# Constant matmuls as fills: 47 ahead of eight items of TensorE's list and 15 in the second norm of a hybrid decoder step

## The chip, the cores and the metric

The kernel runs on all eight cores of one Trainium2 chip. Each core computes 64 of the 512 prompt tokens and one of the eight sample sequences (8 tokens), 72 rows in all, and there is no exchange between the cores. The metric is the device time in microseconds of the slowest core; the smaller the better.

## The reference

One layer of a decoder, run once on a prompt of 512 tokens and once on 8 x 8 new tokens that follow 4096 cached positions (32 pages of 128). Cut to what matters here:

```python
def _layer(x, mods, lw, attend, conv_prefix, h0, chunk, lam_init):
    sh1, sc1, ga1, sh2, sc2, ga2 = mods            # silu(c) @ w_ada + b_ada, in six parts
    h = _rmsnorm(x, g_mix) * (1 + sc1) + sh1       # D_MODEL = 1024
    q, k, v, z, xbc, dt_raw = jnp.split(h @ w_in, SPLITS, axis=-1)
    ...
    att = _diff_combine(attend(q, k, v), ...)      # differential softmax attention, 4 heads
    xbc_act, conv_state = _causal_conv(xbc, conv_prefix, conv_w, conv_b)
    ssd, h_T = _ssd_branch(xbc_act, z, dt_raw, h0, ...)   # Mamba-2 scan, 8 heads
    x = x + ga1 * (jnp.concatenate([att, ssd], axis=-1) @ w_out)
    h2 = _rmsnorm(x, g_ffn) * (1 + sc2) + sh2      # the second norm
    u = jax.nn.relu(h2 @ w_up)                     # 1024 -> 4096
    return x + ga2 * ((u * u) @ w_down), ...
```

All data is float32. The result is normed once more with `g_final`. New keys, values, convolution rows and states are returned as well.

## The kernel before, in words

Every engine walks one hand-written list of items, `MIDDLE + MIXERS`, and then `TAIL`; each engine does its own part of an item, in the order of the list, and waits on semaphores (`S("name")`) for what others must have done. TensorE's part is one long loop over the list (from L572).

**Weights.** 72 slots of 1 MB (8 x 128 rows by 256 columns) are loaded in the order of use by SP's DMA queue (`ring_sem`, `arrived`), each into a place that TensorE has freed (`used`). Dense products are made in three fp32r matmuls for one f32 product (`three`): ScalarE copies the slot to a rounded high part (`split_high`, L310), and VectorE (DVE) subtracts it for the low part (`split_low`, L320). For five slots, `BY_POOL`, GpSimd (POOL) does this, among them out 1, out 2, up 0 and up 1. `parts` waits for the low part.

**Order of TensorE, around the change.** First the sums of squares (L492, L493), then the modulation columns ada 0 to 7 (L473, 2 stationary columns each) with small transposing products (L505). Then the list: `dt` (L527, L528, 8 stationary columns), whose matmuls for f wait for `h_low` f + 1, the low part of the first norm's row block f; x 0, ada 8, 9, x 1, own q, mod 4, ada 10, turn_q (L606), **x 2**, ada 11, K 0 and so on. `K` n (L645) are the scores against four key pages, which POOL gathers by page table (L439), in bank 5; ScalarE copies them to `sc` and counts `s_sb`. ... own C, mod 7, ada 16, K 4, **ada 17**, own z, turn_c, mod 8, ada 18, k 0 ... ScalarE's order there is: split_high of own z's slots, own C's copy, mod 7's, K 4's.

In the second half `pv` n transposes the exponentials (L662) and multiplies the value pages of group n - 1 (L556), again gathered by POOL; `att` n, `att_t`, `att_v` (L678, L688, L697) are the prompt's attention; `tok`, `seg`, `state`, `y` the scan (L711, L713, L721, L725, L734, L743, L747). ... tok 4, **pv 5**, att_v 0, ..., pv 8, pv 9, **o** (L754, waits for DVE's `o_sb`), **mix 1** (L563, transposes of the SSD rows, waits for `mix_ready`), **out_s 0**, mix 0 (transposes of the attention rows, waits for `mix_ready` 2), **out_s 1**, out_s 2, out_s 3. An out_s k is 12 matmuls (L535) of the second half of w_out's rows with the SSD rows; it needs `m_low` 1 only. Behind the list come the 4 x 12 matmuls of the first halves, and the state's last products (L775).

**The second norm.** DVE adds the products to the rows (`x_new`, L1380, L1381), multiplies by the gain (L1397), and after ScalarE's root makes h2 (L1407, `h2_ready`). TensorE transposes it (L563, `turn_rows`), ScalarE and DVE round it to high and low (`m_low` 4, L1127), and 32 slots of up and down follow (L535, with transposes L791).

In DVE's list the rounding of mix 1 stands ahead of the attention rows' norm (L1362 to L1371), in ScalarE's it stands ahead of the split of out 2, which POOL lowers. PSUM bank 5 holds K's and att's scores, bank 4 the ada sums, att_t and out 0.

Of the kernel before, what the change touches and what calls it, by code (L numbers as in the profile page):

```python
# [36 lines left out]
H, HD, VD = 4, 64, 128  # L37
# [12 lines left out]
IT = 256  # L50
# [12 lines left out]
K_ID, K_ONE, K_NM, K_KS2, K_KBC, K_COMB, K_JAB, K_DAB, K_DSEL = 0, 128, 256, 328, 330, 402, 466, 468, 470  # L63
# [98 lines left out]
def program(nc, a, o, scratch):  # L162
    ctx = ExitStack()
    with ctx:
        sems = {}

        def S(name):
            if name not in sems:
                sems[name] = ctx.enter_context(nc.semaphore(name))
            return sems[name]  # L170

        def sb(name, shape, dtype=F32):
            return ctx.enter_context(nc.sbuf_tensor(name, shape, dtype))

        def twin(name, shape):

            with ExitStack() as place:
                rounded = place.enter_context(nc.sbuf_tensor(name + "_r", shape, F32R))
            return sb(name, shape), rounded

        ring, ring_r = twin("ring", [P, SLOTS * SLOT])
        _, high_r = twin("high", [P, 2 * SLOT])
        arena, arena_r = twin("arena", [P, 21844])

# [9 lines left out]
        def at(off, *shape, parts=P):  # L194
            return view(arena, off, shape, parts)
# [28 lines left out]
        mix = at(A_XA, D)  # L224
# [16 lines left out]
        cst = sb("cst", [P, K_N])  # L241
# [22 lines left out]
        bk = [ctx.enter_context(nc.psum_tensor(f"bank{i}", [P, 512], F32)) for i in range(8)]  # L264
        ident, ones = cst[:, K_ID:K_ID + P], cst[:, K_ONE:K_ONE + P]
# [196 lines left out]
        def _(pe):  # L462
            mm, tr = pe.matmul, pe.transpose
# [45 lines left out]
            def pair(item):  # L509

                n = PROJ.index(item)
                if n >= 2:
                    pe.wait_ge(S(f"proj_sb{n % 2}"), n // 2)
                return bk[2 * (n % 2)], bk[2 * (n % 2) + 1]
# [45 lines left out]
            def turn_rows(bank, half):  # L560

                for f in range(4):
                    ins = tr(bank[:, f * OWN:(f + 1) * OWN], mix[0:OWN, (4 * half + f) * P:(4 * half + f + 1) * P], ident[0:OWN, 0:OWN])  # L563
                ins.then_inc(S("rows_ps"), 1)

            def out_half(k, half):
# [2 lines left out]
                return token_tile(bk[OUT_BANKS[k]][0:OWN, 0:IT], w, (mh, ml), 0, OWN,  # L569
                                  range(4 * half, 4 * half + 4), half == 1, half == 0)  # L570

            for item in MIDDLE + MIXERS:  # L572
                kind, n = item
                if kind == "own":
                    m0, m = (T - 76, 76) if n == "C" else (PRE, OWN)
                    b0, _ = pair(item)
# [114 lines left out]
                elif kind == "att_v":  # L691
# [4 lines left out]
                    for t in range(4):  # L696
                        ins = mm(bk[3][0:OWNP, n * VD:(n + 1) * VD], ptc[:, n % 2, t, :], vtk[:, t, n * VD:(n + 1) * VD],  # L697
                                 start=(t == 0), stop=(t == 3))
# [37 lines left out]
                elif kind == "y":  # L736
# [9 lines left out]
                    for h in range(SH):  # L746
                        ins = mm(bk[0][0:OWN, h * SP_:(h + 1) * SP_], lg[0:OWN, h, :], xdt[0:OWN, h * SP_:(h + 1) * SP_],  # L747
                                 start=True, stop=True)
# [23 lines left out]
            for k, (r0, m) in enumerate(((0, OWNP), (OWNP, DT))):  # L772
                for g in range(GR):
                    cols = slice(g * 256, (g + 1) * 256)
                    ins = mm(bk[2 + k][:, cols], btk[r0:r0 + m, 4, g * NS:(g + 1) * NS], xwo[r0:r0 + m, cols],  # L775
                             start=True, stop=True)
            ins.then_inc(S("add_ps"), 1)
            for half in range(2):
                pe.wait_ge(S("h2_ready"), half + 1)
                turn_rows(bk[(6, 0)[half]], half)  # L780
            pe.wait_ge(S("m_low"), 4)

            def turn_u(g):
# [757 lines left out]
```

## Time and profile before

| | us |
|---|---|
| median of 3 runs | 404.94 |
| lowest and highest | 403.94, 406.20 |
| span of the profiled execution, slowest core (core 6) | 402.8 |
| TensorE matmuls busy | 340.3 (85%) |
| TensorE weight loads busy | 275.4 (68%) |
| DVE, ScalarE, POOL busy | 234.1, 177.8, 102.5 |

The span runs from the first to the last instruction of a core; the time of a run is the whole execution of the slowest core, so it is somewhat longer than a span. Lines such as L535 are lines of the kernel. PE is TensorE's matmul, PEld its weight load, ACT is ScalarE, DVE VectorE, POOL GpSimd. PEclk is the clock that TensorE was granted: 1.00 is 2.4 GHz, 0.50 is 1.2 GHz. A plain f32 matmul appears as two records, an fp32r one as one; some records are missing from a trace.

### The profile page before, as it was taken

The page shows a single profiled execution, that of the slowest core. Times are in us where ns is not written, and L with a number is a line of the kernel's source. Part 1 is how long each engine was busy: PE and PEld are TensorE (multiplying, and loading weights), DVE is VectorE, ACT ScalarE, POOL GpSimd, SP SyncE. Part 2 cuts the span into 40 slices and gives each one's busy share as a digit, 9 for nine tenths or more (in the row PEclk, how much of TensorE's full clock was granted, in tenths as well). Part 3 has the DMA queues.
Part 4 walks back from the last instruction along what each step waited for, and adds up shares of the span by engine and source line. Part 5 has one row for each costly group of instructions (what it writes and reads, how often), then busy time and mean ns, then how long its engine had stood idle before and what let it go on. Part 6 is the DMA issues. An engine that isn't in the chain of part 4 may idle for free.

```text
span 402.8 us, 7495 instructions; the slowest of 8 cores (393.9 to 402.8 us)
## 1 busy us (share of the span) xinstructions
PE 340.3 (85%) x2830; PEld 275.4 (68%) x2830; DVE 234.1 (58%) x335; ACT 177.8 (44%) x239; POOL 102.5 (25%) x91
## 2 busy tenths in 40 slices
PE   1866599979996899999999499748529999999993
PEld 0732377777663587668888377538429999999992
DVE  2037666578676342216422612965869877877882
ACT  1413244425356334134432225050436888786651
POOL 1000575004354504532045433430811000000000
PEclk9996679989999599999999957967958999999998
DMA  7999998695988996897736951450843999999930
GB/s 186 327 336 338 317 325 211 202 306 183 308 309 269 310 336 236 255 342 228 275 107 181 282 179 55 156 210 0 264 154 114 329 309 317 334 337 338 346 142 29
DMA packets 18582, 98.49 MB, mean 245 GB/s; under 512 B 3735, under 2 KB 3996, under 8 KB 9076
## 3 DMA queue, kind: packets, MB, share of 16 engines
q1 hardware_dynamic: 12708, 79.98, 60.1%
q0 software_dynamic: 5840, 18.04, 15.4%
q8 instruction: 23, 0.38, 0.4%
q14 instruction: 11, 0.09, 0.1%
HBM read 96.87 MB, written 1.14 MB: 243 GB/s over the span
## 4 chain that ended last, share of the span: by engine, by line
PE 67%; DMA 12%; DVE 11%; issue 4%; ACT 2%; POOL 2%; SPq 1%; DVEq 0%; ACTq 0%; POOLq 0%
PE bank L535 27%; PE bank L527 11%; PE bank L528 10%; DMA ring<-in_weights 7%; PE bank L473 4%; DMA pages<-in_pages_k,idx 3%; DMA pages<-in_pages_v,idx 2%; POOL pages L439 2%; PE bank L645 2%; PE bank L477 2%; PE bank L556 2%; DVE arena L1381 1%; DVE ring_r L320 1%; PE bank L601 1%; DVE arena L1397 1%
## 5 line engine op out<-in xcount | busy, mean ns | idle before, releaser
L535 PE MATMUL bank<-high_r,arena_r 128*72 128x256 f32 (+1 forms) x352 | 68.8, 297 | 2.7 <-DVE arena_r L1127 2.6
L320 DVE TENSOR_TENSOR ring_r<-ring,high_r 128x2048 fp32r<-128x2048 f32 x21 | 52.1, 2488 | 26.1 <-ACT high_r L310 26.0
L535 PE MATMUL bank<-ring_r,arena_r 128*72 128x256 f32 (+1 forms) x224 | 65.5, 292 | 0.0
L527 PE MATMUL bank<-arena_r,high_r 128*128 128x260 f32 x224 | 60.6, 291 | 1.6 <-DVE ring_r L320 1.6
L310 ACT ACTIVATE high_r<-ring 128x2048 fp32r<-128x2048 f32 x24 | 45.7, 1910 | 34.1 <-DMA ring<-in_weights 25.5
L528 PE MATMUL bank<-arena_r,high_r 128*128 128x260 f32 x224 | 59.1, 286 | 0.0
L439 POOL DMA_INDIRECT pages<-in_pages_k,idx x32 | 38.0, 1188 | 69.3 <-PE bank L645 61.5
L535 PEld LDWEIGHTS bank<-high_r,arena_r 128*72 128x72 f32 (+1 forms) x352 | 48.8, 153 | 5.2 <-issue 5.2
L535 PE MATMUL bank<-pages_r,arena_r 128*72 128x256 f32 x288 | 51.6, 281 | 0.1
L527 PEld LDWEIGHTS bank<-arena_r,high_r 128*128 128x128 f32 x224 | 43.0, 192 | 7.7 <-issue 7.7
L439 POOL DMA_INDIRECT pages<-in_pages_v,idx x32 | 31.9, 996 | 57.2 <-PE bank L556 39.1
L817 ACT ACTIVATE arena<-bank 128x260 f32<-128x260 f32 (+8 forms) x54 | 23.7, 473 | 46.8 <-PE bank L528 19.9
L817 ACT ACTIVATE arena<-arena 128x523 f32<-128x523 f32 (+6 forms) x44 | 25.1, 583 | 40.9 <-DVE arena L1381 16.8
L528 PEld LDWEIGHTS bank<-arena_r,high_r 128*128 128x128 f32 x224 | 42.9, 192 | 0.0
L535 PEld LDWEIGHTS bank<-pages_r,arena_r 128*72 128x72 f32 x288 | 37.3, 143 | 0.4 <-issue 0.4
L535 PEld LDWEIGHTS bank<-ring_r,arena_r 128*72 128x72 f32 (+1 forms) x224 | 33.7, 151 | 0.0
L527 PE MATMUL bank<-arena_r,ring_r 128*128 128x260 f32 x112 | 31.9, 285 | 0.0
L528 PE MATMUL bank<-arena_r,ring_r 128*128 128x260 f32 x112 | 31.9, 284 | 0.0
L535 PE MATMUL bank<-arena_r 128*72 128x256 f32 x112 | 29.7, 279 | 0.0
L473 PE MATMUL bank<-ring,cT 128*2 128x256 f32 x336 | 24.0, 413 | 1.8 <-DMA ring<-in_weights 1.8
L320 POOL TENSOR_TENSOR ring_r<-ring,high_r 128x2048 fp32r<-128x2048 f32 x3 | 13.8, 4612 | 45.9 <-ACT high_r L310 45.8
L320 DVE TENSOR_TENSOR ring_r<-ring,pages_r 128x2048 fp32r<-128x2048 f32 x9 | 20.6, 2290 | 4.4 <-ACT pages_r L310 4.2
(253 smaller groups left out, 547.8 us busy)
## 6 DMA issues: line engine op xcount, KB each, us to landing
ring<-in_weights SPq DMA_DIRECT2D x56, 1024.0 KB, 13.7
arena<-in_weights SPq DMA_DIRECT2D x12, 1024.0 KB, 11.7
vtk<-in_weights SPq DMA_DIRECT2D x4, 1024.0 KB, 18.1
arena<-in_x_feat SPq DMA_DIRECT2D x2, 1040.0 KB, 9.4
arena<-in_gains SPq DMA_DIRECT2D x2, 288.0 KB
pages<-in_pages_k,idx POOLq DMA_INDIRECT x32, 9.1
pages<-in_pages_v,idx POOLq DMA_INDIRECT x32, 5.2
near<-bias_table POOLq DMA_DIRECT2D x2, 192.0 KB, 6.2
```

The lines of the kernel that those rows point to most:

```text
L310: nc.scalar.activation(out, slot(n), ACT.Copy).then_inc(S("w_high"), 1)
L320: unit.tensor_tensor(slot_r(n), slot(n), high_of(s)[0], ALU.subtract).then_inc(lowered(n)[0], 1)
L439: pool.indirect_dma_start(pages[:, g % 2, q * TP:(q + 1) * TP], None, src, bass.IndirectOffsetOnAxis(idx[:, page:page + 1], 0))\
L473: ins = mm(bk[4][r:r + 2, cols], cT[:, 2 * f:2 * f + 2], w[:, f, :], start=(f < 4), stop=(f >= 4 + biased))
L477: ins = mm(bk[4][0:2, cols], cst[0:8, K_HOT8 + 2 * c:K_HOT8 + 2 * c + 2], bada[:, cols], start=False, stop=True)
L527: mm(b0[0:m, 0:HF], w_[:, f, c0:c0 + m], x[:, f, 0:HF], start=st, stop=en)
L528: ins = mm(b1[0:m, 0:HF], w_[:, f, c0:c0 + m], x[:, f, HF:T], start=st, stop=en)
L535: ins = mm(out, x_[:, f, m0:m0 + m], w_[:, j, :], start=start and j == 0 and k == 0, stop=stop and j == len(fs) - 1 and k == 2)
L556: ins = mm(bk[6][32 * h:32 * h + 32, 0:VD], pT[0:m, g % 2, q * P + 32 * h:q * P + 32 * h + 32], v_, start=(g == 0 and q == 0), stop=(g == ...
L601: mm(bk[6][0:OWN, :], cst[:, K_KBC:K_KBC + OWN], part[:, :], start=True, stop=True).then_inc(S("mod_ps"), 1)
L645: ins = mm(bk[5][32 * h:32 * h + 32, :], qcur[:, h, :], src[:, :, h, :], start=True, stop=True)
L817: return nc.scalar.activation(out, in_, f, **kw)
```

## The change

TensorE gets matmuls of constants, the identity times the identity and the ones beside it in `cst`, that write a PSUM bank which nothing reads at that time. Their count stands in a dictionary by item; in TensorE's loop they are issued before anything of that item, its waits included. Before three items TensorE waits until the bank's last reader is done: `lam_exp`, `s_sb` 5 and `att_sb` 4. In the second norm ten stand before the wait for h2, behind a new wait for `x_new` 2, and five behind the transposes of h2. No other engine's program changes.

```diff
+            def keep_busy(count, bank):
+
+                for _ in range(count):
+                    mm(bank[:, 0:IT], ident, cst[:, K_ID:K_ID + IT], start=True, stop=True)
+
+            fillers = {("dt", 0): 8, ("x", 2): 6, ("ada", 17): 7, ("pv", 5): 5, ("o", 0): 5, ("mix", 1): 5, ("out_s", 0): 4, ("out_s", 1): 7}
             for item in MIDDLE + MIXERS:
                 kind, n = item
+                if item in fillers:
+                    if item == ("dt", 0):
+                        pe.wait_ge(S("lam_exp"), 1)
+                    if item == ("ada", 17):
+                        pe.wait_ge(S("s_sb"), 5)
+                    if item == ("pv", 5):
+                        pe.wait_ge(S("att_sb"), H)
+                    keep_busy(fillers[item], bk[5])
                 if kind == "own":
...
             ins.then_inc(S("add_ps"), 1)
+            pe.wait_ge(S("x_new"), 2)
+            keep_busy(10, bk[4])
             for half in range(2):
                 pe.wait_ge(S("h2_ready"), half + 1)
                 turn_rows(bk[(6, 0)[half]], half)
+            keep_busy(5, bk[4])
             pe.wait_ge(S("m_low"), 4)
```

## Rows read from the trace of the kernel before

**Rows 1.** Spans of the cores, with their mean granted clock.

```profile
core 0: 393.9 us, clock 0.911
...
core 4: 401.6 us, clock 0.896
```

**Rows 2.** TensorE's waits on core 6: us in total, times, longest.

```profile
PE bank L754 <- DVE o_sb L1358: 3.2, 1, 3.2
```

**Rows 3.** Windows of core 6: busy time of each engine, granted clock, DMA share, GB/s.

```profile
83.00:86.40 3.40, 3.33 (x15) 3.37 (x16) 2.35 (x9) 1.27 (x2) 0.00 (x0) 0.50 0.98 301
...
229.80:246.80 17.00, 15.44 (x109) 12.04 (x110) 3.30 (x7) 5.10 (x9) 3.79 (x4) 0.50 0.45 138
...
274.00:277.50 3.50, 3.50 (x20) 3.50 (x20) 2.40 (x2) 0.41 (x1) 0.00 (x0) 0.50 0.00 0
...
320.00:325.00 5.00, 5.00 (x47) 5.00 (x45) 3.92 (x3) 4.63 (x5) 0.00 (x0) 1.00 0.97 322
```

**Rows 4.** TensorE's timeline, core 6, sums of squares: start, us, line, tiles, [idle before].

```profile
18.43 0.60 PE L492 MATMUL bank<-arena,cst 128*128 128x260 f32 x2
18.87 0.60 PE L493 MATMUL bank<-arena,cst 128*128 128x260 f32 x2
```

**Rows 5.** The same timeline at dt's fifth block and at x 2.

```profile
50.96 0.38 PE L527 MATMUL bank<-arena_r,wdt_h 128*8 128x260 f32 x1 [3.83 <-DVE arena_r L1112]
...
83.07 0.56 PE L527 MATMUL bank<-arena_r,high_r 128*128 128x260 f32 x1 [1.58 <-DVE ring_r L320]
```

**Rows 6.** Core 6: ada 17, K 4's copy on ScalarE, and own z in the chain.

```profile
133.59 1.96 PE L473 MATMUL bank<-vtk,cT 128*2 128x256 f32 x16
...
135.01 0.59 ACT L817 ACTIVATE arena<-bank 128x512 f32<-128x512 f32 x1
...
136.50 7.84 PE bank L535 x48
```

**Rows 7.** Core 4: ada 17, and K 4's copy on ScalarE.

```profile
126.76 1.07 PE L473 MATMUL bank<-vtk,cT 128*2 128x256 f32 x16
...
129.22 0.59 ACT L817 ACTIVATE arena<-bank 128x512 f32<-128x512 f32 x1
```

**Rows 8.** TensorE's waits on core 4: us in total, times, longest.

```profile
PE bank L527 <- DVE ring_r L320: 6.5, 2, 5.3
...
PE bank L556 <- DMA pages<-in_pages_v,idx: 5.4, 1, 5.4
```

**Rows 9.** Core 4: k 0's weights in the chain, and the window of k 0's start.

```profile
122.12 15.10 DMA ring<-in_weights
...
141.90:147.70 5.80, 5.79 (x27) 5.80 (x28) 2.10 (x15) 2.37 (x6) 0.00 (x0) 0.50 1.02 342
```

**Rows 10.** TensorE's timeline, core 6: first and last of the later value page matmuls.

```profile
231.36 1.94 PE L556 MATMUL bank<-pages,arena 128*32 128x128 f32 x32 [4.21 <-DMA pages<-in_pages_v,idx]
...
259.28 0.42 PE L556 MATMUL bank<-qtok,arena 8*32 8x128 f32 x8
```

**Rows 11.** The same two places on core 0.

```profile
228.60 1.94 PE L556 MATMUL bank<-pages,arena 128*32 128x128 f32 x32 [1.78 <-issue]
...
250.95 0.42 PE L556 MATMUL bank<-qtok,arena 8*32 8x128 f32 x8
```

**Rows 12.** TensorE's timeline, core 6: mix 1, mix 0, L775, h2's transposes, up 0.

```profile
264.80 0.71 PE L563 MATMUL bank<-cst,arena 72*128 72x72 f32 x4 [0.87 <-DVE small L1341]
...
273.77 0.71 PE L563 MATMUL bank<-cst,arena 72*128 72x72 f32 x4 [4.13 <-DVE small L1374]
...
285.69 2.18 PE L775 MATMUL bank<-arena 64*128 64x256 f32 x8
298.38 1.37 PE L563 MATMUL bank<-cst,arena 72*128 72x72 f32 x8 [10.50 <-DVE arena L1407]
301.07 0.67 PE L535 MATMUL bank<-high_r,arena_r 128*72 128x256 f32 x2 [1.33 <-DVE arena_r L1127]
```

**Rows 13.** ScalarE's timeline, core 6: the split of up 0.

```profile
281.63 1.92 ACT L310 ACTIVATE high_r<-ring 128x2048 fp32r<-128x2048 f32 x1 [6.64 <-PE bank L535]
```

## The prediction

> **What bounds the kernel now.** I read the spans of the cores first: the metric is the slowest of eight, core 6 with 402.8 us, but core 4 has 401.6 and core 0 393.9 [rows 1]. A gain must reach every slow core. Next TensorE's waits: 10.5 us in the second norm, 4.2 before the value pages, 4.1 before `mix 0`, 3.2 before `o` [rows 2, 10, 12]. They end with DVE or a transfer, and nothing in the change shortens them. Last the windows with the granted clock. It has two levels, 0.50 (1.2 GHz) and 1.00 (2.4 GHz), and it is low behind waits: after x 2's, for 17 us after the value pages', until 277.5 after mix 0's [rows 3]. The change can buy only this: TensorE work that now runs at 0.50 and sits on the path. A fill that runs while real work is ready costs its own length.
>
> **Price of a fill.** A plain f32 matmul, 128x128 stationary, 256 columns. The nearest rows are the sums of squares, 128x128 by 260: warm, one starts 0.44 us after the other; at half the clock 0.88 [rows 4]. A weight matmul of the dense stages takes 5.80 / 27 = 0.215 us cold [rows 9], and warm 5.0 / 47, with a missing record or two 0.115 [rows 3]; warm it is 0.10 cheaper. So a fill costs what four weight matmuls cost. 62 fills are added, 47 ahead of items and 15 in the norm: 62 x 0.44 = 27 us if nothing hid them.
>
> **dt, 8 fills.** The products of f = 0 to 3 are ready at once, those of f = 4 at 50.96 after 3.83 us of idle [rows 5]. The fills (3.5 us warm, some 5 if the clock falls meanwhile) push the first half to about 52; the second half then runs warm, but can't end before DVE has made the last low part. x 0 gains 0.5 us; bounds -1.5 (all warm) and +0.5.
>
> **x 2, 6 fills.** Its matmuls start at 83.07 after 1.58 us of idle [rows 5]; the fills take 2.6, so it starts 1.0 late. Its first 15 matmuls are cold [rows 3], 1.5 saved if the clock stays: -0.5. If it falls all the same, +1.1. Where the clock is high there now, +1.0 stands alone.
>
> **ada 17, 7 fills and a new wait for `s_sb` 5.** `s_sb` 5 is ScalarE's copy of K 4's scores, and ScalarE reaches it only behind a `split_high` (which waits for a weight transfer), own C's copy and mod 7's. On core 6 the copy runs from 135.01 to 135.6, while ada 17 had started at 133.59 [rows 6]; on core 4 from 129.22 to 129.8 against 126.76 [rows 7]. So TensorE stalls 2.0 us on core 6 and 3.1 on core 4, and only then come the fills, 3.1 us warm. All behind (ada 17, own z, k 0) waits in TensorE's queue. On core 4 these 6.2 us meet the 5.3 us wait before k 0 [rows 8], for weights whose transfer was released at 122.1, ahead of the new wait [rows 9]; 0.9 is left, and k 0's 27 cold matmuls run warm, -2.7. Core 4: -1.8, or 0 if the stall itself lets the clock fall. Core 6 has no wait before k 0; own z's 48 matmuls take 7.84 us there instead of 5.5, so the clock is low until about 141 [rows 6]. The fills start at 135.6, 7 x 0.88 = 6.1, ada 17 starts 8.1 later, and the 7.4 us that ran cold until 141 now run warm, -3.8: +4.3. Bounds +2.5 (clock up one step earlier) and +5.
>
> **pv 5, 5 fills.** TensorE idles 4.21 us before the value pages at 231.36 [rows 10]; 5 x 0.44 = 2.2 fits. [...] Core 0 takes 251.4 - 228.6 = 22.8 us from the first page matmul to the last, core 6 259.7 - 231.4 = 28.3 [rows 10, 11]. So the fill saves 5.5 us on core 6 if the clock holds (7.7 at most, half of the busy 15.4), less on cores like 0, and nothing where the wait left over still drops it. Core 4's wait is 5.4 us [rows 8], 3.2 would be left, so I count nothing there.
>
> **o, 5 fills.** 2.2 us inside the 3.2 us wait [rows 2]: 0, clock held. **mix 1, 5 fills.** The wait there is only 0.87 us [rows 12]. 2.2 - 0.9 = 1.3 late, less 0.4 for warmer work: +0.9. It is on the path: DVE takes `rows_low` of mix 1 ahead of the norm of the attention rows. **out_s 0, 4 fills.** Its parts are ready about 2 us after mix 1's transposes start; 1.8 us fit, 0.
>
> **out_s 1, 7 fills.** These stand behind mix 0's transposes (273.77), so the 4.13 us wait isn't filled; it is over. TensorE then has 3 x 12 matmuls of out_s 1 to 3 and 4 x 12 of the other halves ready, 84 in a row, until 285.69 [rows 12]. The clock is low until 277.5 whatever is run [rows 3]. Seven fills take that cold time (3.8 of them in 3.3 us) and 1.4 us more; 84 matmuls at 0.1175 follow. With 0.45 for the transposes, 0.45 + 4.7 + 9.9 = 15.0 against 285.6 - 273.8 = 11.8: +3.2; if the clock held, +1.4. All behind it hangs on this end: ScalarE splits up 0 at 281.63 when TensorE frees the place [rows 13], POOL lowers up 0 and up 1 after that, and DVE's norm steps run only beside or after it. I carry +3.2.
>
> One rule speaks of this. The Trainium skill (TensorE: Matmul & The Clock Gate, Loop structure matters more than you think) says that long waits between bursts of matmuls let the clock fall; the wait before mix 0 shows it, 0.50 behind it [rows 3], and the fill that would answer the rule would stand ahead of mix 0, not of out_s 1. With the clock held the term would be 1.4, by the rows it is 3.2.
>
> **Second norm, 10 and 5 fills.** The first ten wait for `x_new` 2 and start about a microsecond after TensorE's last matmul (287.9); they need 4.4 us warm, 8.8 cold, and the transposes come at 298.38 after 10.5 us [rows 12]: hidden. Then TensorE idles for 5 us, longer than the 4.2 of pv 5 that lost the clock, so I expect it low at the transposes. The five behind them have a hole of 1.33 us [rows 12] and take 2.2 to 4.4: up 0 starts 1 to 3 us late. Against this they bring the rise of the clock forward, worth up to 1.7 in up 0. Sum 0, bounds -1.5 and +1.5.
>
> [...]
>
> **The sum.** Core 6: -0.5 - 0.5 + 4.3 - 5.5 + 0.9 + 3.2 + 0 = +1.9. Core 4: -0.4 + 1.0 - 1.8 + 0 + 0.9 + 3.2 = +2.9, from 401.6 to 404.5. The slowest core ends about 2.3 us later, 405.1 against 402.8. That span lies 2.1 under the median 404.94; with the same offset 407.2.
>
> **Rivals.** (1) Faster: the fills hold the clock nearly everywhere, also at out_s 1 and in the norm: core 6 gives -0.5 - 0.5 + 2.5 - 5.5 + 0.9 + 1.4 - 1.5 = -3.2, core 4 -0.4 + 1.0 - 1.8 - 5.5 + 0.9 + 1.4 - 1.5 = -5.9; the slowest ends near 399.6, so 402. For it: the 17 us at 0.50 [rows 3]. Against: waits of 4 to 5 us stay in front of mix 0 and the h2 transposes. It decides once out_s 1's term is under 2 and pv 5 pays on all slow cores. 0.22. (2) A draw: pv 5 saves its 5.5 on all slow cores, and at ada 17 the loss is the lower bound: core 6 +0.1, so 405. For it: the wait before k 0 that takes up the stall on core 4. 0.30. (3) The stall grows: ada 17's slot is freed 6 to 8 us late, transfers behind it in SP's queue start late, and k 1 to k 3 wait for weights, up to the 5.3 us seen before k 0. On core 4 TensorE has only two such waits in the whole run [rows 8], so there is room: +6, 411. 0.06. (4) My forecast, fills in front of ready work cost more than the clock gives back: 0.42.
>
> **Numbers.** A measurement of this kernel can tell about 0.5%, 2.0 us. Forecast 407.2, its own range 405.5 to 410. Over all cases 402 to 411. Faster 0.22, same 0.30, slower 0.48.
>
> **What would show it.** At ada 17 a TensorE wait on ScalarE of 2 to 5 us, then seven fills. At pv 5 a clock of 1.00 behind the pages' wait on more cores than now. Between mix 0's transposes and out_s 1 a block of fills of 3 to 5 us, at 0.50 in part, and ScalarE's split of up 0 later by the same. The wait before the h2 transposes split in two, the clock at 0.50 there. The forecast is wrong if out_s 1's fills run warm, if no wait on `s_sb` shows, or if the slow cores fall together by more than 2 us.

## The result, and the profile after

The changed kernel takes 415.05 us (median of 6 runs, 411.95 to 443.08), the kernel before beside it 405.69 (6 runs, 403.94 to 407.43). The ratio is 1.0207, 95% interval 1.0159 to 1.0255: 8.4 us slower. I had said 407.2, within 402 to 411. The direction was right, the size outside my range. (Some executions run in a slower state; they enter neither ratios nor stage lengths, so of `a_no_outs1` and `b_no_ada17`, whose profiles were taken in it, only the times are used.)

Spans of the cores in the changed kernel, with the mean granted clock; they answer to [rows 1]:

```profile
core 0: 398.9 us, clock 0.945
core 1: 413.6 us, clock 0.921
core 2: 412.9 us, clock 0.926
core 3: 405.4 us, clock 0.942
core 4: 407.0 us, clock 0.942
core 5: 411.4 us, clock 0.946
core 6: 402.9 us, clock 0.945
core 7: 408.6 us, clock 0.940
```

The clock is up on every core and the kernel is slower all the same. Core 6, the slowest of before, is where it was (402.8 and 402.9); the end is now set by core 1. The mean of the eight spans went from 399.0 to 407.6, 8.6 us: the loss is on the average core and not on the slowest alone.

The fills are one group of the page (busy time, mean ns of one, idle before it and what ended most of that); they leave two records each:

```profile
L575 PE MATMUL bank<-cst 128*128 128x256 f32 x124 | 38.7, 477 | 3.7 <-ACT arena L834 2.7
```

TensorE's timeline on core 1 at the places that the change touches (start, us, line, tiles, records, idle before); line 563 is the transposes, 535 the dense products, 556 the value pages, 473 ada's, 789 the kernel before's 775. The view that shows pv 5's fills begins at 231 us and has 7 of their 10 records:

```profile
135.91 5.20 PE L575 MATMUL bank<-cst 128*128 128x256 f32 x14 [2.66 <-ACT arena L834]
141.04 1.04 PE L473 MATMUL bank<-vtk,cT 128*2 128x256 f32 x16
...
230.70 1.67 PE L575 MATMUL bank<-cst 128*128 128x256 f32 x7
...
237.40 1.93 PE L556 MATMUL bank<-pages,arena 128*32 128x128 f32 x32 [4.59 <-DMA pages<-in_pages_v,idx]
...
280.71 0.71 PE L563 MATMUL bank<-cst,arena 72*128 72x72 f32 x4 [5.06 <-DVE small L1391]
281.21 5.90 PE L575 MATMUL bank<-cst 128*128 128x256 f32 x14
286.77 0.58 PE L535 MATMUL bank<-high_r,arena_r 128*72 128x256 f32 x2
...
296.89 2.18 PE L789 MATMUL bank<-arena 64*128 64x256 f32 x8
```

Two signs that I had named are there: a wait on ScalarE at ada 17 and seven fills behind it, and fills between mix 0's transposes and out_s 1 (281.21 to 286.77, 5.6 us, where I had said 3 to 5). ScalarE's split of up 0 comes 3 us later behind mix 0's transposes, on the mean of the cores, as I had also said. An idle wait of 4.59 us still stands in front of the value pages, behind pv 5's fills. The fourth sign, the clock at 1.00 behind that wait on more cores than now, came too, yet the mean of the stretch got no shorter. In the kernel before, the first 32 page matmuls ran cold on all eight cores (1.89 to 1.94 us); in the changed one they ran warm on cores 4, 5 and 7 (1.08 us), half warm on core 0 (1.39) and cold on the other four, core 6 among them.

Core 1 by windows (busy time of each engine, granted clock, DMA share, GB/s), answering to [rows 3, 9]:

```profile
135.90:141.00 5.10, 5.09 (x14) 3.94 (x14) 1.62 (x2) 0.00 (x0) 3.73 (x3) 0.61 1.00 335
141.00:150.80 9.80, 9.80 (x90) 6.77 (x89) 3.68 (x11) 2.66 (x3) 0.00 (x0) 1.00 0.78 280
239.00:256.00 17.00, 17.00 (x98) 12.51 (x90) 3.30 (x7) 7.29 (x10) 6.00 (x7) 0.60 0.28 80
281.20:286.80 5.60, 5.60 (x17) 4.50 (x16) 3.79 (x3) 0.41 (x1) 0.00 (x0) 0.52 0.01 3
286.80:296.90 10.10, 10.10 (x87) 9.85 (x85) 2.38 (x4) 3.72 (x2) 2.01 (x1) 1.00 0.30 103
```

At out_s 1 the fills run at 0.52, nearly all at the low level, and the work behind them at 1.00: the engine warms up on the fills instead of on the work. Behind ada 17 the same. Behind the value pages core 1 is at 0.60 for the 17 us, as core 6 of before was at 0.50.

Where the 8.6 us of the average core went. I read the start of each stage off TensorE's timeline on all eight cores and averaged:

| stretch (mean of eight cores, us) | before | after | change | my term |
|---|---|---|---|---|
| to x 0's start | 56.8 | 57.4 | +0.6 | dt -0.5 |
| x 0 to x 4 | 46.7 | 47.6 | +1.0 | x 2 -0.5 to +1.0 |
| K 4's scores to v 0 (ada 17, own z, the k's) | 54.8 | 56.7 | +1.9 | +4.3 (core 6), -1.8 (core 4) |
| v 0 to the last page matmul | 72.4 | 72.6 | +0.2 | pv 5: -5.5 (core 6), 0 (core 4) |
| o to mix 0's transposes | 10.9 | 11.9 | +1.0 | mix 1 +0.9, out_s 0 0 |
| mix 0's transposes to the products of the added rows | 12.1 | 15.2 | +3.1 | out_s 1 +3.2 |
| h2's transposes to the last matmul | 96.8 | 97.3 | +0.5 | norm 0 |

The stretches not shown and the rounding make up the other 0.3. Each column is one execution, so a difference of some tenths means little. Two places stand out. The stretch with the value pages gives nothing back, and the start of the kernel (dt, x 0, x 2) costs 1.6. That is as much as my upper bounds together (dt +0.5, x 2 +1.1); my sums had -1.0 there on core 6 and +0.6 on core 4.

### The profile page after: what moved, and what is told of

Read it like the earlier page. It is cut to its first block, busy times and chain, and to the rows that moved or that the text cites. A ratio compares the mean times of both kernels' runs of the same rounds, so it can differ in the third digit from the quotient of the medians.

```text
span 413.6 us, 7747 instructions; the slowest of 8 cores (398.9 to 413.6 us)
## 1 busy us (share of the span) xinstructions
PE 366.1 (89%) x2954; PEld 297.3 (72%) x2954; DVE 231.4 (56%) x335; ACT 177.1 (43%) x239; POOL 103.1 (25%) x91
## 4 chain that ended last, share of the span: by engine, by line
PE 71%; DMA 11%; DVE 8%; issue 4%; POOL 2%; ACT 2%; SPq 1%; DVEq 0%; ACTq 0%; POOLq 0%
PE bank L535 26%; PE bank L527 10%; PE bank L528 10%; PE bank L575 6%; DMA ring<-in_weights 5%; PE bank L473 4%; DMA pages<-in_pages_v,idx 3%; DMA pages<-in_pages_k,idx 3%; POOL pages L439 2%; PE bank L659 2%; PE bank L556 2%; PE bank L477 2%; PE bank L615 1%; DVE arena L1398 1%; DVE arena L1414 1%
## 5 line engine op out<-in xcount | busy, mean ns | idle before, releaser
L535 PE MATMUL bank<-high_r,arena_r 128*72 128x256 f32 (+1 forms) x352 | 63.4, 282 | 0.0
L535 PE MATMUL bank<-ring_r,arena_r 128*72 128x256 f32 (+1 forms) x224 | 62.6, 280 | 0.0
L527 PE MATMUL bank<-arena_r,high_r 128*128 128x260 f32 x224 | 59.9, 288 | 0.0
L528 PE MATMUL bank<-arena_r,high_r 128*128 128x260 f32 x224 | 58.4, 282 | 0.0
L527 PEld LDWEIGHTS bank<-arena_r,high_r 128*128 128x128 f32 x224 | 42.2, 188 | 6.0 <-issue 5.9
L535 PEld LDWEIGHTS bank<-high_r,arena_r 128*72 128x72 f32 (+1 forms) x352 | 45.3, 141 | 1.6 <-issue 1.3
L528 PEld LDWEIGHTS bank<-arena_r,high_r 128*128 128x128 f32 x224 | 42.1, 188 | 0.0
L575 PE MATMUL bank<-cst 128*128 128x256 f32 x124 | 38.7, 477 | 3.7 <-ACT arena L834 2.7
L575 PEld LDWEIGHTS bank<-cst 128*128 128x128 f32 x124 | 29.6, 246 | 11.7 <-issue 6.2
L535 PEld LDWEIGHTS bank<-ring_r,arena_r 128*72 128x72 f32 (+1 forms) x224 | 31.6, 141 | 0.0
L1098 DVE COPY part<-bank 128x512 f32<-128x512 f32 x12 | 8.3, 688 | 34.3 <-PE bank L477 23.2
## 6 DMA issues: line engine op xcount, KB each, us to landing
ring<-in_weights SPq DMA_DIRECT2D x56, 1024.0 KB, 10.9
pages<-in_pages_k,idx POOLq DMA_INDIRECT x32, 10.4
```

Of the source, the lines that this page charges most:

```text
L527: mm(b0[0:m, 0:HF], w_[:, f, c0:c0 + m], x[:, f, 0:HF], start=st, stop=en)
L528: ins = mm(b1[0:m, 0:HF], w_[:, f, c0:c0 + m], x[:, f, HF:T], start=st, stop=en)
L535: ins = mm(out, x_[:, f, m0:m0 + m], w_[:, j, :], start=start and j == 0 and k == 0, stop=stop and j == len(fs) - 1 and k == 2)
L575: mm(bank[:, 0:IT], ident, cst[:, K_ID:K_ID + IT], start=True, stop=True)
L1098: v.tensor_copy(part[:, :], bk[4][:, :]).then_inc(S("part_sb"), 1)
```

## The experiments

Each is either the changed kernel with one part undone or altered, or the kernel before with one part or a few. The diffs show the dictionary of fills; "no norm fills" means that the ten and five of the second norm and the wait for `x_new` 2 are left out. Ratios are to the kernel before, run on the same chip beside it. The last column is the difference of the mean span of the eight cores, averaged over its runs, with its standard error; it is steadier than the slowest core, as it doesn't depend on which core draws the bad stretch.

| kernel | ratio, 95% interval | mean span, us |
|---|---|---|
| changed, without out_s 1's fills | 1.0037 [0.9969, 1.0105] | +3.2 (0.8) |
| changed, without ada 17's fills and wait | 1.006 [0.9981, 1.0138] | +2.9 (1.1) |
| changed, ada 17's wait but no fills there | 1.0087 [1.0042, 1.0132] | +3.8 (0.5) |
| changed, out_s 1's fills moved ahead of mix 0 | 1.0066 [1.002, 1.0111] | +2.9 (0.5) |
| changed, without pv 5's fills | 1.0261 [1.021, 1.0311] | +8.1 (0.4) |
| changed, nine fills at pv 5 | 1.0105 [1.0064, 1.0147] | +5.5 (0.4) |
| before + pv 5's five | 0.9938 [0.9896, 0.9981] | -2.4 (0.3) |
| before + nine at pv 5 | 0.9889 [0.983, 0.9949] | -2.1 (0.3) |
| before + dt's eight | 1.0056 [1.0005, 1.0107] | +2.4 (0.4) |
| before + x 2's six | 1.0002 [0.9952, 1.0051] | +0.2 (0.4) |
| before + dt's and x 2's | 0.9995 [0.9959, 1.0032] | +1.3 (0.4) |
| before + ada 17's seven and wait | 1.0041 [1.0001, 1.008] | +1.6 (0.5) |
| before + out_s 1's seven | 1.01 [1.0064, 1.0137] | +4.6 (0.8) |
| before + the norm's ten and five | 0.9989 [0.9949, 1.003] | -0.7 (0.3) |
| before + fills at o, ahead of mix 0, ahead of h2 | 0.998 [0.9934, 1.0027] | -2.3 (0.4) |
| the same + eight at pv 5 | 0.9803 [0.9754, 0.9853] | -6.0 (0.3) |

**out_s 1's fills.** Undone in the changed kernel, moved ahead of the wait, and alone:

```diff
-            fillers = {..., ("out_s", 0): 4, ("out_s", 1): 7}
+            fillers = {..., ("out_s", 0): 4}                       # a_no_outs1
+            fillers = {..., ("out_s", 0): 4, ("mix", 0): 7}        # d_mix0
+            fillers = {("out_s", 1): 7}                            # r_outs1_alone, no norm fills
```

> The change without the seven fills ahead of out_s 1. Theory 1, fills in front of ready work: in the changed kernel mix 0's transposes to the first matmul of out_s 1 take 5.1 us on the mean of the cores (0.5 before) and the 84 matmuls behind take 10.1 (11.7 before), so 3.0 us go there on every core; without them these two stretches come back to about 0.5 and 11.7 and the kernel is about 3 us faster than the change, 5 us slower than before. Theory 2, the fills pay for themselves through a warm clock in up and down: the time stays at the change's, 8 us over before.

> The change with out_s 1's seven fills moved ahead of mix 0, into the wait of 5.1 us for the attention rows. Theory: 7 x 0.44 = 3.1 us fit into the wait, the clock is still high at out_s 1, the transposes to the 84th matmul take 0.5 + 10 us instead of 15.2, so 4.7 us less than the change and 1.6 less than before in that stretch. Rival: the rest of the wait, 2 us, still drops the clock on some cores, and these show 0.5 + 11.7.

> The kernel before with out_s 1's seven fills alone. My forecast +3.2 us: 4.6 us more between mix 0's transposes and out_s 1's first product, 1.6 less from there to the products of the added rows, on every core alike, and the same at the end: ratio 1.006 to 1.009. The rival: the lead that the core gains in the norm or in the up stage gives some of it back: under 1.005.

They are the largest loss: 1.0% alone (interval 0.64 to 1.37), and 1.4 to 1.7 points less in the changed kernel when they are moved or gone. In the traces of both the changed kernel and the one with this part alone, mix 0's transposes to out_s 1 take 4.6 to 4.9 us more on the mean of the cores and out_s 1 to the added rows 1.6 less, as forecast. The slowest core of the kernel with this part alone (core 5):

```profile
282.55 0.71 PE L563 MATMUL bank<-cst,arena 72*128 72x72 f32 x4 [4.12 <-DVE small L1388]
283.05 4.78 PE L575 MATMUL bank<-cst 128*128 128x256 f32 x14
```

The wait of 4.12 us is untouched and the fills come behind it. Moved ahead of mix 0, they lie in the wait (core 3; line 563 is the transposes, line 535 out_s 1's products, and the window is from the transposes to the added rows):

```profile
272.27 3.18 PE L575 MATMUL bank<-cst 128*128 128x256 f32 x14
277.51 0.44 PE L563 MATMUL bank<-cst,arena 72*128 72x72 f32 x4 [2.05 <-DVE small L1391]
281.36 0.43 PE L535 MATMUL bank<-pages_r,arena_r 128*72 128x256 f32 x2 [0.47 <-DVE ring_r L320]
```

```profile
277.50:288.50 11.00, 10.52 (x88) 10.11 (x88) 6.13 (x7) 4.13 (x3) 1.98 (x1) 1.00 0.27 66
```

The clock is held through the whole stretch, and it is 11.0 us long here where it was 11.9 on core 6 of before [rows 12] and 12.1 on the mean of its cores. So this cold stretch was worth about a microsecond. TensorE was busy for 10.4 to 10.5 us of the 11.0; for the other 0.5 to 0.6 us it waited once for DVE's low part of a slot (0.47 us on core 3). The expectation's rival came true as well, on half of the cores: on cores 0, 1, 3 and 6 the clock was held, on 2, 4, 5 and 7 it fell all the same behind the 2.05 us of wait that were left, and there the stretch took 11.8 us. With eight fills the clock was held on all eight cores in `i_hidden_only` and on four in `m_o_mix0_norm` (both below), so this too differs from trace to trace.

**ada 17.** Without both; with the wait alone; alone:

```diff
-            fillers = {..., ("ada", 17): 7, ...}
+            fillers = {...}                          # b_no_ada17: no entry, so no wait either
+            fillers = {..., ("ada", 17): 0, ...}     # c_ada17_wait: the wait stays
+            fillers = {("ada", 17): 7}               # q_ada17_alone, no norm fills
```

> The change without the seven fills ahead of ada 17 and without their wait for s_sb 5. Theory 1: K 4 to ada 17 goes back from 9.8 us to about 1, the wait before k 0 comes back, and from K 4 to v 0 about 2 us are won against the change (5.5 lost at ada 17 and k 0 together, less what the warm clock gives). Theory 2, the wait before k 0 swallows all of it: no difference from K 4 to v 0.

> The change with the wait for s_sb 5 ahead of ada 17 kept, but none of its seven fills. It tells the stall from the fills. If the stall is the greater part, K 4 to ada 17 takes some 6 us of the 9.8, and the clock falls in it; if the fills are, it takes 3 to 4. From K 4 to v 0 I expect 1 to 2 us less than in the change.

> The kernel before with ada 17's wait and seven fills alone. My forecast: core 6 4.3 us later, core 4 1.8 us sooner. By the changed kernel's stages from K 4's scores to v 0, 1.9 us later on the mean of the cores, 8.7 lost at ada 17 and 6.8 given back before v 0; by leaving the part out, 3.2 us. So v 0 starts 1.5 to 3.5 us later, ratio 1.004 to 1.010. The rival: transfers that start late as well, more than 5 us at v 0 or at the pages.

Alone it costs 0.4% (0 to 0.8), 1.6 us on the mean span; taken out of the changed kernel it brings 1.5 points, with an interval so wide (0.9981 to 1.0138) that the two don't contradict each other. Of these, 1.2 points come back when the fills go and the wait stays (1.0087); the 0.3 that the wait adds to that can't be told from none. With the wait and no fills, TensorE stands 2.0 to 5.5 us at ada 17, mean 3.0, and ada 17 takes 1.9 us instead of 1.04 on all eight cores, which is the low clock (in the kernel before it was cold on three). Core 6 of that kernel:

```profile
136.31 1.89 PE L473 MATMUL bank<-vtk,cT 128*2 128x256 f32 x16 [3.50 <-ACT arena L834]
```

The wait has a bad tail. In the kernel with nine fills at pv 5, core 3 stood 8.15 us, since ScalarE, in front of the copy of K 4's scores, waited twice for a weight transfer:

```profile
139.44 6.15 PE L575 MATMUL bank<-cst 128*128 128x256 f32 x14 [8.15 <-ACT arena L834]
```

```profile
130.84 1.91 ACT L310 ACTIVATE high_r<-ring 128x2048 fp32r<-128x2048 f32 x1 [1.94 <-DMA ring<-in_weights]
136.15 1.91 ACT L310 ACTIVATE high_r<-ring 128x2048 fp32r<-128x2048 f32 x1 [3.40 <-DMA ring<-in_weights]
...
138.71 0.59 ACT L834 ACTIVATE arena<-bank 128x512 f32<-128x512 f32 x1
```

It ties TensorE to the transfers of the weights through ScalarE's queue.

**pv 5's fills, by dose.** None, five and nine, in the kernel before and in the changed one:

```diff
+            fillers = {("pv", 5): 5}                 # e_pv5_alone, no norm fills
+            fillers = {("pv", 5): 9}                 # f_pv5_nine, no norm fills
-            fillers = {..., ("pv", 5): 5, ...}
+            fillers = {...}                          # n_no_pv5
+            fillers = {..., ("pv", 5): 9, ...}       # p_after_pv5_nine
```

> The kernel before with pv 5's five fills alone. By my forecast the fills hold the clock and the long stretch behind the value pages (28.3 us on cores 4, 6 and 7 of before, 22.8 on core 0) goes away on most slow cores: some 22 us on at least six or seven cores, and the slowest core 2 to 5.5 us sooner, ratio 0.987 to 0.995. The rival by now, from the changed kernel where cores 1, 2 and 3 took 28 us: whether the clock falls in that wait is drawn by how long the wait is on each core, five fills (2.2 us) only shorten it; two to four cores still take 28 us, other ones than before, and the ratio is 0.995 to 1.005.

> The kernel before with nine fills at pv 5 (3.9 us warm) and nothing else. In the kernels so far the stretch behind the value pages took 28 us on the cores where 3.8 us or more of the wait was left, and 21 to 23 us elsewhere: three or four of eight cores with no fills, one with five alone, three in the changed kernel, none with eight. If what is left of the wait decides it, nine fills leave under 3 us and no core takes 28 us; the gain is that of five fills or more: ratio 0.984 to 0.993. The rival: the kernel with eight gained through its other fills, and here the ratio stays at that of five alone, 0.994 or above, or the fills themselves make the transposes late (mean wait on core 0 of before was only 2 us) and eat it.

> The changed kernel without pv 5's five fills and their wait. Alone they made the kernel before 0.6% faster. If the parts add up, the changed kernel gets slower without them: ratio to the kernel before 1.022 to 1.030, and three or four cores take 28 us behind the pages. The rival: in the changed kernel, where cores 1, 2 and 3 took 28 us with them, they bought nothing: ratio 1.015 to 1.022.

> The changed kernel with nine fills at pv 5 instead of five. If the step of my forecast that failed is that five leave too long a wait, no core takes 28 us here and the ratio falls from 1.021 to 1.007 to 1.015. The rival: the slowest core is made by the stands in x 0 and the rest, and the ratio stays at 1.016 or above.

The dose shows in the ratios twice: 1, 0.9938, 0.9889 in the kernel before, 1.0261, 1.0207, 1.0105 in the changed one. Five are worth 0.5 to 0.6%, nine 1.1 to 1.6%. Five differ from none clearly in the kernel before, and nine from five in the changed one; the other neighbours overlap in their intervals. On the mean span of the kernel before five and nine are alike (-2.4 and -2.1), so it is on the slowest core that nine seem to help more.

The traces offer a reason, the count of cores that take 27 to 28.5 us from the first to the last later page matmul instead of 21 to 23. Over the traces: with no fills at pv 5, 25 of 72 cores (nine kernels, one to four cores in each); with five, 7 of 32; with eight or nine, 0 of 24. It isn't always the same core. Four of the kernels run the same instructions up to the end of the pages, and the long stretch fell on cores 4, 6 and 7 of before, 1, 4, 5 and 6 of `h_norm_alone`, 1, 3, 5 and 7 of `r_outs1_alone` and core 2 of `m_o_mix0_norm`. The length of the wait decides only in part. Counted from the start of pv 5's transposes to the first page matmul, under 2.5 us none of 35 cores took the long stretch, from 2.5 to 4 us 6 of 39, from 4 to 5.5 us 12 of 38, and above 5.5 us 14 of 16. Nor is a cold start enough: 28 cores began the pages cold and took the long stretch, but 40 others began cold and took about 22.5 us, and where the start was warm it was mostly 21. What makes the clock stay low for 17 us on one core and come back within a few on another isn't shown.

Core 0 and core 5 of the kernel with five alone, and core 5 of the one with nine:

```profile
227.52 2.32 PE L575 MATMUL bank<-cst 128*128 128x256 f32 x10
232.77 1.08 PE L556 MATMUL bank<-pages,arena 128*32 128x128 f32 x32 [2.49 <-DMA pages<-in_pages_v,idx]
```

```profile
224.85 2.32 PE L575 MATMUL bank<-cst 128*128 128x256 f32 x10
233.53 1.94 PE L556 MATMUL bank<-pages,arena 128*32 128x128 f32 x32 [5.92 <-DMA pages<-in_pages_v,idx]
```

```profile
229.71 4.05 PE L575 MATMUL bank<-cst 128*128 128x256 f32 x18
234.12 1.08 PE L556 MATMUL bank<-pages,arena 128*32 128x128 f32 x32
```

The first page matmuls tell the clock by themselves: 1.08 us for 32 warm, 1.94 cold. Core 5 with five fills still idles 5.92 us, took 28.4 us for the stretch, and was that run's slowest.

**dt and x 2.**

```diff
+            fillers = {("dt", 0): 8, ("x", 2): 6}    # g_dt_x2, no norm fills
+            fillers = {("x", 2): 6}                  # j_x2_alone, no norm fills
+            fillers = {("dt", 0): 8}                 # k_dt_alone, no norm fills
```

> The kernel before with dt's eight and x 2's six fills alone. By my forecast x 0 starts 0.5 us sooner and x 2 ends the same: ratio 0.997 to 1.002. The rival, from the changed kernel (x 0 0.6 us later, and 2.1 us more from x 0's start to x 2's, 1.1 less from x 2's to x 4's): x 4 starts 1 to 2 us later on average over the cores, ratio 1.002 to 1.006, and on two or three cores TensorE stands for 1 to 2 us in the middle of x 0 with nothing that released it. If those stands come from anything else than these fills, they are absent here.

> The kernel before with x 2's six fills alone. They stand behind x 0, so if dt's fills cause the stands of 1 to 2 us in x 0, none is here: under 1.5 us of issue time on any core between 57 and 100 us, under 2.5 us summed over the cores (1.7 in the kernel before, 7.5 with both), x 4 0 to 0.5 us later on average, ratio 0.998 to 1.002. The rival, that the longer code of the loop or x 2's fills cause them: sum over 5 us here.

> The kernel before with dt's eight fills alone. If they cause the stands in x 0: 5 to 10 us of issue time summed over the cores between 57 and 100 us, on the cores of one die, with the transfers saturated and the clock at 1.00 at x 0's start where it was 0.50 before; x 2's products of those cores 0 to 6 us later, the mean 0 to 1 us later, ratio 0.998 to 1.005. The rival: sum under 3 us, and my forecast's -0.5 us holds.

x 2's fills are neutral: its products start 1.0 us later and the stretch to x 4 is 1.1 shorter. dt's cost 0.56% alone (0.05 to 1.07), 2.4 us on the mean span. The kernel with dt's and x 2's together doesn't bear that out on the slowest core: 0.9995 (0.9959 to 1.0032), and 1.3 us on the mean span. So dt's fills cost something on the average core, and by the two ratios between nothing and 0.6% in the time.

Core 5 of the kernel with dt's alone, where TensorE stood in the middle of x 0, with nothing that released it (timeline, then windows):

```profile
60.67 0.28 PE L527 MATMUL bank<-arena_r,ring_r 128*128 128x260 f32 x1 [0.80 <-issue]
62.14 0.28 PE L528 MATMUL bank<-arena_r,ring_r 128*128 128x260 f32 x1 [1.19 <-issue]
62.88 0.39 PE L527 MATMUL bank<-arena_r,high_r 128*128 128x260 f32 x1 [0.46 <-issue]
```

```profile
52.00:56.00 4.00, 3.55 (x28) 2.08 (x25) 3.78 (x9) 3.18 (x6) 3.10 (x3) 1.00 1.00 329
...
60.00:62.00 2.00, 0.28 (x1) 0.19 (x1) 0.00 (x0) 0.00 (x0) 2.00 (x4) 1.00 0.96 307
...
64.00:67.00 3.00, 3.00 (x16) 3.00 (x15) 0.00 (x0) 0.10 (x1) 2.79 (x6) 0.50 1.01 219
```

The same windows of core 5 in the kernel before:

```profile
52.00:56.00 4.00, 3.96 (x20) 2.24 (x19) 3.34 (x9) 2.24 (x4) 2.96 (x4) 0.50 0.99 311
...
60.00:62.00 2.00, 2.00 (x19) 2.00 (x18) 0.00 (x0) 0.00 (x0) 2.00 (x4) 1.00 1.02 346
...
64.00:67.00 3.00, 3.00 (x29) 1.53 (x28) 2.12 (x5) 3.00 (x3) 1.30 (x3) 1.00 1.04 227
```

With the fills, dt's second half runs at 1.00 instead of 0.50, as I had said. Then TensorE starts one matmul in 2 us where it started 19, and the clock falls to 0.50 behind that, so x 0 ends later than without fills. On the mean of the cores the stretch from x 0 to x 4 is 1.8 us longer in this trace; by v 0 all but 0.1 us is made up (both against the one trace of before), so where the loss in the time arises isn't traced to the end. Idle time put down to "issue" between 57 and 100 us, summed over the eight cores: 6.2 to 9.6 us in six of the seven kernels with dt's fills (3.1 in the seventh, mean 6.8), and 1.7 to 4.7 in the nine without (mean 2.5). That it comes with these fills is shown for the sum, though two kernels without them, at 3.8 and 4.7, lie above the 3.1; what is late isn't shown.

**The norm's fills alone, and only hidden fills.** The kernel before with fills only ahead of waits, for the whole length of each, and the same without pv 5's:

```diff
+            fillers = {}                                           # h_norm_alone, ten and five in the norm
+            fillers = {("pv", 5): 8, ("o", 0): 5, ("mix", 0): 8}   # i_hidden_only
+            fillers = {("o", 0): 5, ("mix", 0): 8}                 # m_o_mix0_norm
...
             pe.wait_ge(S("x_new"), 2)
-            keep_busy(10, bk[4])
+            keep_busy(16, bk[4])                                   # i and m
             for half in range(2):
...
-            keep_busy(5, bk[4])                                    # i and m: none behind h2's transposes
```

> The kernel before with the norm's ten and five fills alone. By my forecast no change (0, bounds -1.5 and +1.5 us): in the changed kernel up 0 started 2.0 us later behind the h2 transposes and the rest was 1.5 us shorter, so +0.5 us and a ratio of 0.999 to 1.003. The rival: the clock is held into the up stage and 1.5 us or more are won, ratio under 0.997.

> Only fills that stand ahead of a wait and should fit in it: eight at pv 5 (wait of 4.2 us on core 6), five at o (3.2 us), eight ahead of mix 0's transposes (4.1 us), sixteen in the norm ahead of h2 (10.5 us), none elsewhere. If a held clock is worth what the cold stretches suggest, the pages' stretch is 22 us on all cores, out_s 1 to 3 take about 10 us instead of 11.7, and the slowest core gains 3 to 7 us: ratio 0.983 to 0.993. The rival: the clock is lost all the same in the small work around the waits, so the fills buy nothing and cost nothing: ratio 0.997 to 1.003.

> The hidden fills without pv 5's: five at o, eight ahead of mix 0's transposes, sixteen in the norm ahead of h2. By the stages of the kernel with all hidden fills this part gives about 0.3 at mix 1's products, 0.9 between out_s 1 and the last product of the added rows, 0.3 at the transposes of h2 and 0.9 from up 0 on: 2 us in all, ratio 0.993 to 0.997, and two to four cores still take 28 us behind the pages. The rival: it carries half of the 2% or more, ratio under 0.991.

The norm's fifteen are a draw, as forecast: up 0 starts 1.6 us later and the rest is 1.6 shorter. h2's transposes and the fills ahead of them on core 6 of that kernel:

```profile
292.93 4.55 PE L575 MATMUL bank<-cst 128*128 128x256 f32 x20 [1.01 <-DVE arena L1398]
302.41 1.38 PE L563 MATMUL bank<-cst,arena 72*128 72x72 f32 x8 [4.92 <-DVE arena L1424]
```

The version with hidden fills alone beats both kernels: 399.13 us against 406.72 for the kernel before, 2.0% faster (1.5 to 2.5), 6.0 us on the mean span. No core takes the long stretch. Its slowest core, core 3:

```profile
232.48 3.62 PE L575 MATMUL bank<-cst 128*128 128x256 f32 x16
235.94 0.60 PE L676 MATMUL bank<-cst,arena 128*128 128x128 f32 x4
236.62 1.08 PE L556 MATMUL bank<-pages,arena 128*32 128x128 f32 x32
...
287.00 8.83 PE L575 MATMUL bank<-cst 128*128 128x256 f32 x32 [1.04 <-DVE arena L1397]
296.48 0.44 PE L563 MATMUL bank<-cst,arena 72*128 72x72 f32 x4 [0.65 <-DVE arena L1423]
```

```profile
236.60:257.60 21.00, 20.98 (x237) 15.05 (x237) 11.57 (x11) 8.75 (x13) 12.27 (x9) 1.00 0.63 189
```

The fills take up the wait almost to its end and the pages' stretch is 21.0 us at 1.00. Without pv 5's eight the gain on the slowest core can't be told from none (0.998), though the mean span is 2.3 us less: in its trace the cores gain 1.8 us from h2's transposes to the last matmul and 0.7 between mix 0's transposes and the added rows, where the clock was held on four of the eight. The first of the two kernels came out better than expected (0.983 to 0.993), the second worse (0.993 to 0.997).

## Why the prediction was wrong

**The step that failed: pv 5.** I took the long stretch behind the value pages for a property of a core. Core 6 had it [rows 10] and got -5.5, core 4 had it too and got 0 because its wait was long [rows 8], and cores without it got nothing either way. In fact the cores that take it differ from trace to trace, also between kernels that are the same up to there; without fills it was 25 of 72, about one in three. Core 6 did gain what I said (28.1 to 22.3 us), but by luck: the fills did not hold its clock, its first page matmuls ran cold (1.94 us) as before. Cores 1, 2 and 3 went from 22.5 to 28.1, 28.4 and 28.4, and two of them became the slowest. The mean of the cores lost 0.2 in that execution; over many runs five fills are worth 0.6%, some 2.5 us. My sum for the slowest core held a gain of 5.5 where the fills are worth some 2.5. With -2.5 at pv 5 the same terms give core 6 +4.9 us, 409.8 with the same offset; with 0, as on the average core of that execution, +7.4 us and 412.3.

**A second miss: dt.** I gave -0.5, with +0.5 as the upper bound. Alone the fills cost 0.56%, 2.3 us, with x 2's beside them nothing that can be told, and 1.3 to 2.4 us on the mean span. The first half of the step held (dt's work runs warm, x 0 starts at the same time); I had not seen that x 0 itself could become slower. Idle of the kind that shows up, up to 0.5 us a time and with no releaser, is already in the trace of before in the same place; I hadn't read it. I had also misread the block: the products wait at 50.96 for the fourth block, f = 3, not the fifth, as 18 records of the 48 come before it, six for each f.

**Right, in mechanism and size.** out_s 1: forecast +3.2, stages +3.1, alone 1.0%, with an interval of 2.6 to 5.6 us that holds the term. The fills ran at 0.52 and the work behind them at 1.00, as argued. My other value, +1.4 with the clock held, was added up too low: 0.45 + 7 x 0.44 + 9.9 - 11.8 is +1.6. mix 1 and out_s 0: +0.9 and +1.0. x 2: within its bounds. The norm: 0, and alone 0.9989; the idle wait of 4.92 us behind the ten fills was there, against the 5 that I expected.

**Half right: ada 17.** The mechanism held: the average core lost 1.9, and in the profiled execution core 6 lost 4.3 and core 4 gained 0.1, where I had said +4.3 and -1.8, with 0 on core 4 if the stall itself lets the clock fall. The kernel with the wait alone shows that it does: ada 17 took 1.9 us cold behind stalls of 2.0 us and more, 2.4 on core 4. That core 6's number was hit is in part luck. The changes of the eight cores ran from -0.3 to +5.0, and core 6 of before happened to be the quickest from K 4's scores to v 0 (52.0 us against a mean of 54.8).

**The sum.** My two cores ended at 404.7 and 404.5, so by the terms alone the slowest core was 404.7; the 405.1 that I carried has 0.4 more, for which no term stands. Alone the parts give dt 0.56, x 2 0.02, ada 17 0.41, pv 5 -0.62, out_s 1 1.00, the norm -0.11, and o, mix 1 and out_s 0 by the stages 1.0 us or 0.25: together 1.5%. The whole measured 2.07 (1.59 to 2.55). Each of the six has an error of some 0.4, so the parts add up within what can be told. With the kernel that has dt's and x 2's together in place of the two alone, the sum is 0.9%, and the gap to the whole is a little larger than these errors explain. So up to 1.2 points may come from the meeting of the parts, which no run here isolates; o, mix 1 and out_s 0 have no run of their own either.

**The rivals.** That fills hold the clock nearly everywhere and it pays (rival 1) fell at out_s 1 and at dt. The draw (rival 2) fell at pv 5, whose 5.5 us did not come on the slow cores. That ada 17's stall grows (rival 3) was seen as a tail of single cores: core 7 of the changed kernel stood 6.35 us there and reached v 0 with 5.0 us more. The forecast's own mechanism, fills in front of ready work cost more than the clock gives back, stands, and moving out_s 1's fills ahead of the wait shows it from the other side.

The Trainium skill (TensorE: Matmul & The Clock Gate, Loop structure matters more than you think) says that a long wait between bursts of matmuls drops the clock. The traces agree at mix 0, where 0.50 stood behind a wait of 4.13 us [rows 3, 12], and in most cases at the pages. They add that a held clock pays less than the cold time suggests: with 1.00 from mix 0's transposes to the added rows that stretch was still 11.0 us long.

## What to carry to other kernels

A fill pays if it lies inside a wait, and the more surely the nearer it reaches to the wait's end (at pv 5, eight or nine fills against five). Placed behind the wait, or ahead of work that is ready, the engine warms up on the fill instead of on the work, and the kernel pays for the fills. A stretch that is slow on some cores and not on others must be priced by how often it strikes over all cores and executions, not by the core that happened to be slowest in the one trace at hand. And before counting a cold stretch at half its length, look what bounds it warm: behind mix 0 TensorE's own work got 1.6 us shorter with the clock held (12.1 to 10.4 or 10.5 us of busy time), and 0.5 to 0.6 us of that went into a wait for DVE's preparation of a weight slot.

## What was not expected of the hardware

In x 0 TensorE stands for up to 1.9 us at a time with nothing that released it, while the DMA share is near 1 (0.96 in the window above in which one matmul started). It did so more on the cores of one die than of the other: on cores 0 to 3 in the six kernels that ran on one chip, on cores 4 to 7 in the eight that ran on two others. And it did so more with dt's fills, which have the engine at 1.00 when x 0 starts.

A transfer that could be late is the instructions themselves. On the changed kernel's slowest core a queue of that kind moved 24 pieces, 0.39 MB / 24 = 16 KB each:

```profile
q8 instruction: 24, 0.39, 0.4%
```

The Trainium skill (Runtime: NRT & Kernel Launch, Instruction fetch mechanics) says that each engine's sequencer fetches its code in blocks of 16 KiB over a DMA queue of its own while it works, and that the cost of this is mostly hidden. The size agrees with the row. But the traces speak against these pieces as the cause. From 56 to 64 us, around the stands on core 5 of the kernel with dt's fills alone, its instruction queues moved this:

```profile
q14 instruction: 1, 0.01, 0.3%
```

On core 5 of the kernel before, which did not stand there, they moved this:

```profile
q8 instruction: 1, 0.02, 0.7%
q14 instruction: 1, 0.01, 0.3%
```

No piece of 16 KB came at the end of those stands. The small piece on the other queue is in both kernels, so it doesn't tell them apart. What TensorE waited for stays open.
